# Residue-ordered values stored a second time, fewer loads per head pair, and near tables built by VectorE in a decoder layer

## The diff under test

The projections store the values a second time, ordered by residue, into a new DRAM tensor `vf_d`: four transfers after each of the 32 blocks. `VF` is then loaded in one transfer a piece. The loads of the first two pairs, and the first tables, are asked for one dense head later. The near tables `TT3` are ordered by VectorE (`tn`) in two steps a pair, each with two strided copies, a memset and three plain copies; GpSimd keeps the keys and the far tables in two parts.

```diff
-for _k, _tile in enumerate([("b", 0, 0), ("b", 0, 0), ("b", 1, 0), ("b", 2, 0), ("b", 2, 0), ("b", 3, 0), ("b", 4, 0)]):
+for _k, _tile in enumerate([("b", 1, 0), ("b", 1, 0), ("b", 2, 0), ("b", 2, 0), ("b", 3, 0), ("b", 3, 0), ("b", 4, 0)]):
     bring(_tile, ("lp", 0, _k))
-for _k, _tile in enumerate([("b", 4, 0), ("b", 5, 0), ("b", 6, 0), ("b", 6, 0), ("b", 7, 0), ("f", 0, 0), ("f", 0, 2)]):
+for _k, _tile in enumerate([("b", 5, 0), ("b", 5, 0), ("b", 6, 0), ("b", 6, 0), ("b", 7, 0), ("f", 0, 0), ("f", 0, 2)]):
     bring(_tile, ("lp", 1, _k))
...
-bring(("b", 0, 0), ("lt", 0))
+bring(("b", 1, 0), ("lt", 0))
...
-for _k in range(3):
+for _k in range(2):
     bring(("b", 5 + _k, 0), ("tp", 0, _k))
+    bring(("b", 6 + _k, 0), ("tn", 0, _k))
     for _p in range(3):
         bring(("n", _p, 1 + _k), ("tp", _p + 1, _k))
+        bring(("n", _p, 2 + _k), ("tn", _p + 1, _k))
...
+    vf_d = scratch("vf_d", [4, 32 * 8, 16 * 130])
...
-                            q.wait_ge(la_in[load % 2], 16 * 17 * (load // 2 + 1))
+                            q.wait_ge(la_in[load % 2], 48 * (load // 2 + 1))
                         if kind == "f":
-                            q.wait_ge(tp_done, 3 * load + 2)
+                            q.wait_ge(tp_done, 2 * load + 2)
...
-                    q.wait_ge(tp_done, 3 * load + (3 if kind == "n" else 2))
+                    q.wait_ge(*((tn_done, 2 * load + 2) if kind == "n" else (tp_done, 2 * load + 2)))
...
+                elif k == "tn":
+                    _, pair, hd = t
+                    P = PA[pair % 2]
+                    q.wait_ge(lt_in[pair % 2], LT_NEED * (pair // 2 + 1))
+                    near = P["nr3"][:, hd, :].rearrange("p (d a r) -> p d r a", a=8, r=16)
+                    T = P["TT3"][:, hd, :]
+                    n0 = 2 * (2 * pair + hd)
+                    for slot, d0, n in ((0, 0, 3), (7, 1, 2)):
+                        e.tensor_copy(out=T[:, slot * 128:(slot + n) * 128].rearrange("p (d r a) -> p d r a", r=16, a=8),
+                                      in_=near[:, d0:d0 + 2 * n - 1:2]).then_inc(tn_tmp, 1)
+                    e.memset(T[:, 768:896], 0.0)
+                    q.wait_ge(tn_tmp, n0 + 2)
+                    e.tensor_copy(out=T[:, 384:768], in_=T[:, 0:384])
+                    e.tensor_copy(out=T[:, 1408:1536], in_=T[:, 896:1024])
+                    e.tensor_copy(out=T[:, 1152:1408], in_=T[:, 896:1152]).then_inc(tn_done, 1)
...
         def gp_tables(q, e, pair, part):
...
-            else:
-                e.memset(P["TT3"][:, :, 768:896], 0.0)
-                for hd in range(2):
-                    near = P["nr3"][:, hd, :].rearrange("p (d a r) -> p d r a", a=8, r=16)
-                    for slot, d0, n in ((0, 0, 3), (3, 0, 3), (7, 1, 2), (9, 1, 2), (11, 1, 1)):
-                        tt = e.tensor_copy(out=P["TT3"][:, hd, slot * 128:(slot + n) * 128].rearrange("p (d r a) -> p d r a", r=16, a=8),
-                                           in_=near[:, d0:d0 + 2 * n - 1:2])
-                tt.then_inc(tp_done, 1)
...
-                for a in range(8):
-                    src = bass.AP(va_d.tensor, ((pair * 128 + a) * 32 + 16 * half) * 130, [[130, 16], [8 * 32 * 130, 16], [1, 130]])
-                    e.dma_start(out=P["VF"][a:128:8, half, :, :], in_=src).then_inc(la_in[i], 16)
+                e.dma_start(out=P["VF"][:, half].rearrange("p r d -> p (r d)"),
+                            in_=vf_d[pair][128 * half:128 * half + 128, :]).then_inc(la_in[i], 16)
...
-                elif k == "va" and t[2] == 3:
-                    s = t[1]
-                    for bb, uu in va_use[s]:
-                        q.wait_ge(free[bb], uu + 1)
+                elif k == "va":
+                    _, s, j, b, u = t
+                    q.wait_ge(free[b], u + 1)
                     q.wait_ge(va_one, s + 1)
-                    e.dma_start(out=va_d[:, :, 4 * s:4 * s + 4, :].rearrange("a p n d -> p a n d"), in_=VaS[s % 2]).then_inc(va_out[s % 2], 16)
+                    for pair in range(4):
+                        dst = bass.AP(vf_d.tensor, (pair * 32 + 4 * s + j) * 128 * 130, [[130, 16], [16 * 130, 8], [1, 130]])
+                        e.dma_start(out=dst, in_=VaS[s % 2][:, pair, j, :]).then_inc(va_out[s % 2], 16)
+                    if j == 3:
+                        e.dma_start(out=va_d[:, :, 4 * s:4 * s + 4, :].rearrange("a p n d -> p a n d"), in_=VaS[s % 2]).then_inc(va_out[s % 2], 16)
...
-        LT_NEED = 16 * 2 * 9
+        LT_NEED, VA_OUT = 16 * 2 * 9, 16 * 17
```

More of the change, by code:

```diff
@@ L508, in build_program @@
         lk_in = [sem(f"lk_in{i}") for i in range(2)]
-        tp_done = sem("tp_done")
+        tp_done, tn_tmp, tn_done = sem("tp_done"), sem("tn_tmp"), sem("tn_done")
         s_full, e_done, ma_done, mb_done, pv_done = sem("s_full"), sem("e_done"), sem("ma_done"), sem("mb_done"), sem("pv_done")
@@ L1158, in dve_p @@
                     if s >= 2:
-                        q.wait_ge(va_out[s % 2], 16 * (s // 2))
+                        q.wait_ge(va_out[s % 2], VA_OUT * (s // 2))
                     dst = VaS[s % 2][:, :, j, :].rearrange("p a (h d) -> p a h d", d=65)[:, :, :, 0:64]
@@ L1414, in gp_tables @@
             q.wait_ge(lt_in[pair % 2], LT_NEED * (pair // 2 + 1))
[L1415 to L1424, removed]
-            else:
-                e.memset(P["TT3"][:, :, 768:896], 0.0)
-                for hd in range(2):
-                    near = P["nr3"][:, hd, :].rearrange("p (d a r) -> p d r a", a=8, r=16)
-                    for slot, d0, n in ((0, 0, 3), (3, 0, 3), (7, 1, 2), (9, 1, 2), (11, 1, 1)):
-                        tt = e.tensor_copy(out=P["TT3"][:, hd, slot * 128:(slot + n) * 128].rearrange("p (d r a) -> p d r a", r=16, a=8),
-                                           in_=near[:, d0:d0 + 2 * n - 1:2])
-                tt.then_inc(tp_done, 1)
+            q.wait_ge(lk_in[pair % 2], 32 * (pair // 2 + 1))
+            if pair:
+                q.wait_ge(s_full, far_end[pair - 1] + 1)
+            for b0 in (16 * part, 16 * part + 8):
+                e.tensor_copy(out=r3(KF3.rearrange("p r c -> p (r c)"), 8).rearrange("p (r b) a -> p b r a", b=32)[:, b0:b0 + 8],
+                              in_=P["K"].rearrange("p (b r a) -> p b r a", r=16, a=8)[:, b0:b0 + 8])
+            c0 = 64 * part
+            f0 = P["fr3"][:, :, 256 * part:256 + 128 * part].rearrange("p h (i a) -> p h i a", a=16)[:, :, :, 0:8]
+            e.tensor_copy(out=P["TF4"][:, part, :, c0:128].rearrange("p h (i a) -> p h i a", a=8), in_=f0).then_inc(tp_done, 1)
         def gp_a(q, e):
@@ L1488, in stage_1_over @@
             for i in range(2):
-                q.wait_ge(va_out[i], 64)
+                q.wait_ge(va_out[i], 4 * VA_OUT)
                 q.wait_ge(vb_out[i], 64)
@@ L1601, in sp_a @@
                     if pair >= 2:
-                        q.wait_ge(tp_done, 3 * (pair - 1))
+                        q.wait_ge(tp_done, 2 * (pair - 1))
+                        q.wait_ge(tn_done, 2 * (pair - 1))
                     load_tables(q, e, pair)
```

## The computation

```python
def reference(x, ...):                       # x: (4, 4096, 1024)
    xn = rms_norm(x, norm_mix_g)
    qa, ka, va, c_q, c_kv, k_rope = split(xn @ w_in)
    # head group A: 8 heads of 64; branches (window, dilation) (128,1), (512,4), (2048,16)
    # query t attends in a branch to keys t - d*j, j = 0..w/d, logits + T5 bias of the distance
    out_a = dilated_attention(rms_norm(qa), rms_norm(ka), va, rel_bias)
    # head group B: 8 heads, dense causal softmax over low-rank queries, keys and values
    out_b = causal_block_attention(qb, kb, vb)
    h = x + concat(out_a, out_b) @ w_o
    return h + square(relu(rms_norm(h) @ w_ff1)) @ w_ff2
```

## Where the time went without the edit

| what | value |
|---|---|
| time, median of 3 runs | 1517.6 us (1517.22 to 1520.08) |
| the profiled execution: its own time, and its span | 1519.35 us, 1517.8 us |
| spans of the eight cores | 1499.1 to 1517.8 us |
| busy share of the span: TensorE, ScalarE, VectorE, GpSimd | 84%, 49%, 37%, 22% |
| 0 to 430 us: TensorE, ScalarE busy; granted clock | 339.9, 235.4 us; 0.97 |
| 470 to 580 us: TensorE, ScalarE busy; granted clock | 80.5, 77.0 us; 0.80 |
| 580 to 765 us: TensorE, ScalarE, VectorE, GpSimd busy; granted clock | 125.6, 108.5, 125.5, 116.8 us; 0.77 |
| 765 to 1010 us: TensorE, ScalarE busy; granted clock | 219.2, 207.3 us; 0.97 |
| waits of SyncE's queue in the first 450 us, summed | 363.9 us |

### One profiled run, no edit

The page is one execution under the profiler, slowest core; times in us unless marked ns, Lnnn a source line. Parts: engine busy times, 40 slices in busy tenths (PEclk is TensorE's granted clock), DMA queues, the critical chain, the costliest instruction groups (busy, mean ns, idle before and its releaser), DMA issues.

```text
span 1517.8 us, 23095 instructions; the slowest of 8 cores (1499.1 to 1517.8 us)
## 1 busy us (share of the span) xinstructions
PE 1276.9 (84%) x7064; PEld 604.1 (40%) x7064; DVE 559.0 (37%) x938; ACT 737.9 (49%) x1357; POOL 333.8 (22%) x344
## 2 busy tenths in 40 slices
PE   0988878889875678666699999688899999999998
PEld 0444444444432334333333333244444444444444
DVE  5544455554521136776611211135431330321321
ACT  2556566465545677555599999622320220310310
POOL 4152151331500135677221101122100000000000
PEclk9999999999987777777799999899999999999999
DMA  9925424332266632652385655099902102002001
GB/s 176 195 82 141 127 71 131 96 98 62 43 140 128 135 86 53 141 119 65 83 139 109 116 110 101 18 212 273 208 2 75 37 1 83 28 15 70 29 28 56
DMA packets 110359, 147.31 MB, mean 97 GB/s; under 512 B 39040, under 2 KB 83072, under 8 KB 109472
## 3 DMA queue, kind: packets, MB, share of 16 engines
q1 hardware_dynamic: 60096, 89.41, 20.6%
q0 software_dynamic: 25248, 26.06, 12.0%
q10 hardware_dynamic: 24896, 30.37, 8.7%
HBM read 130.03 MB, written 41.70 MB: 113 GB/s over the span
## 4 chain that ended last, share of the span: by engine, by line
PE 64%; ACT 8%; DMA 8%; issue 5%; DVE 4%; POOL 4%; SPq 3%; ACTq 2%; DVEq 0%; POOLq 0%
PE pp L902 15%; PE pp L912 15%; PE pp L833 9%; PE pp L868 8%; DMA h_d<-arena 4%; PE pp L700 4%; PE pp L686 4%; ACT arena L1052 3%; PE pp L708 3%; POOL arena L1430 2%; PE pp L772 2%; SPq L1522 1%; PE pp L675 1%; ACT arena L956 1%; PE pp L667 1%
## 5 line engine op out<-in xcount | busy, mean ns | idle before, releaser
L1052 ACT ACTIVATE arena<-pp,arena 128x1024 bf16<-128x1024 f32 (+7 forms) x384 | 296.9, 917 | 68.5 <-issue 36.4
L833 PE MATMUL pp<-arena 96*128 96x512 bf16 (+3 forms) x640 | 190.5, 366 | 52.1 <-ACT arena L1052 40.6
L1076 ACT ACTIVATE arena<-pp 128x512 f32<-128x512 f32 x128 | 76.4, 597 | 315.5 <-PE pp L902 313.8
L902 PE MATMUL pp<-arena 128*128 128x512 bf16 x1024 | 223.6, 381 | 0.0
L912 PE MATMUL pp<-arena 128*128 128x512 bf16 x1024 | 221.7, 379 | 0.0
L868 PE MATMUL pp<-arena 128*65 128x512 bf16 (+3 forms) x640 | 192.9, 371 | 14.0 <-DVE arena L1268 12.6
L1408 POOL TENSOR_TENSOR arena<-arena 64x512 bf16<-64x512 f32 x64 | 88.4, 1382 | 367.6 <-DMA arena<-rd_d 361.2
L902 PEld LDWEIGHTS pp<-arena 128*128 128x128 bf16 x1024 | 100.7, 98 | 122.0 <-issue 2.5
L912 PEld LDWEIGHTS pp<-arena 128*128 128x128 bf16 x1024 | 100.2, 98 | 120.8
L1312 DVE TENSOR_TENSOR arena<-arena 128x512 bf16<-128x512 f32 x128 | 88.6, 693 | 136.7 <-ACT arena L1076 136.7
L833 PEld LDWEIGHTS pp<-arena 96*128 96x128 bf16 x640 | 52.1, 100 | 167.0 <-issue 154.0
(11 more groups left out here) (143 smaller groups left out, 1454.2 us busy)
## 6 DMA issues: line engine op xcount, KB each, us to landing
arena<-xr SPq DMA_DIRECT2D x48, 512.0 KB, 6.3
arena<-w_ff POOLq DMA_DIRECT2D x16, 1024.0 KB, 17.4
arena<-rd_d SPq DMA_DIRECT2D x32, 256.0 KB, 3.9
h_d<-arena SPq DMA_DIRECT2D x16, 512.0 KB, 8.8
arena<-h_d SPq DMA_DIRECT2D x16, 512.0 KB, 3.5
out<-arena SPq DMA_DIRECT2D x16, 512.0 KB, 2.7
va_d<-arena SPq DMA_DIRECT2D x8, 520.0 KB, 5.0
vb_d<-arena SPq DMA_DIRECT2D x8, 520.0 KB, 8.1
```

Source lines behind the costliest of these rows:

```text
L833: mm = e.matmul(pairs[p][:, lo * 128:hi * 128], lhsT=P["K"][:, n * 128:(n + 1) * 128], rhs=P["Q"][:, lo * 128:hi * 128], start=True, stop= ...
L902: mm = e.matmul(ps[b], lhsT=W13[:, kk, f * 128:(f + 1) * 128], rhs=hnT4[:, c, kk, :], start=(kk == 0), stop=(kk == 7))
L1052: e.activation(out=pf[:, i0 * 128:1024], in_=pairs[p][:, i0 * 128:1024], func=AF.Exp, scale=rkB3[:, n, h:h + 1]).then_inc(e_done, 1)
L1076: e.activation(out=rl[n % 2], in_=ps[b], func=AF.Relu).then_inc(free[b], 1)
```

## A guess before measuring

The path ending last was taken to hold ScalarE's first-load wait and issuing, then GpSimd's near tables among the pairs. Gains 13 + 10 + 17 less 3 for the projections made 37 us: 1481 us, range 1461 to 1506.

## Measured

The edit saved 0.98% of the run time.

The changed kernel is faster by 1.0%: the ratio to the kernel before is 0.9902, 95% interval 0.9872 to 0.9931. Of its five executions two had a die at a lower granted clock and are left out; the other three took 1499.9 to 1504.6 us. The profiled execution took 1502.96 us, its span is 1501.4 us. Forecast were 37 us; measured are about 15.

The account below looks back on a forecast made before the run.

Parts of the forecast that it names:

- three places that were named: Attention's start, first dense tiles and pairs, each with something on the path that ends last; 13, 10 and 17 us claimed.
- The wait at the start of the attention: Attention's start: pair loads asked a head later cover ScalarE's 17.4 us wait, the store only some 4 us later; 13 us.
- The issuing in the dense tiles: First dense tiles: ScalarE sets the pace, fewer load issues save 17 us, TensorE's lower clock takes part back; 10 us.
- The near tables: Pairs: output scaling no longer behind near tables in GpSimd's queue, VectorE orders them at about 1.6 us a step; 17 us net.
- The projections: Projections: 128 more SyncE issues, at most 0.78 us each, 100 us against 363.9 us of waiting; 3 us added.
- The feared 50 us: Projections: extra stores in SyncE's in-order queue hold back x loads and staging buffers; 50 us, time 1531 us; no separate chance.

## Looking back

### Why the prediction was wrong

Faster was right, and the main cause of the measured outcome is one of the three places that were named: ScalarE issues 8 loads of the residue-ordered values in place of 64. With the eight transfers a piece put back alone, the changed kernel took 1520.6 us in place of 1503.0, no less than the kernel before. But 37 us were forecast and about 15 came, less than half, because two of the three gains were not there.

**The wait at the start of the attention, forecast at 13 us: lost.** The reasoning was that the extra stores delay the last store of the dense values by 4 us and that a head of exponentials covers that. They delayed its issue by 10.4 us (448.8 to 459.2 at the median of the cores) and its landing by 9.5 (464.3 to 473.7 on the slowest cores), so ScalarE's wait only moved one head on: 14.1 us before, 11.0 after on those cores, and the second of the dense heads ended 3.3 us later than before. This is the step that failed. The mechanism behind it was right: in the kernel before, with the loads asked for one head later and nothing else changed, the stretch from the first exponential to the end of the second head took 29.7 us in place of 39.1, and the time fell from 1515.9 to 1509.9. What was mis-sized is the delay by the last strip's stores. The forecast counted eight of them, the late ones; but there are sixteen, and at 0.60 us for a median issue they come to 9.6 us, nearly all of the 10.4. Eight stand ahead of the loads of the dense heads in SyncE's queue and eight behind them, so both the loads and the store come later. Once its issue starts the store takes as long to land as before, 13.0 us against 13.3. With those stores taken out of the last strip the wait fell to 2.9 us and the time to 1491.3. With the same stores issued by GpSimd the store of the dense values left 8.0 us sooner but landed under 3 us sooner, behind full transfer engines, and the time stayed at 1502.1. Taking the issues off the queue was not enough while the bytes stayed in that strip; as GpSimd's queue also cuts the stores into other packets, how much of the wait is issue and how much packets stays open.

**The issuing in the dense tiles, forecast at 10 us: 14.2.** The 28 issues of 0.62 us that go there are 17 us, and TensorE at its lower clock was to give part of it back. It hardly did: putting the eight loads back cost 16.0 us from the second to the eighth head and 4.1 in the pairs, where little was expected. TensorE's mean granted clock between those heads, as a share of full speed, rose from 0.81 before to 0.86 and was 0.78 with the eight loads put back. In this stretch, where ScalarE sets the pace, nearly every microsecond of issuing came back; in the pairs, where as much issuing went, about a quarter.

**The near tables, forecast at 17 us: none that the time shows.** The two pieces of 14.4 and 13.0 us on the chain were taken as price of the tables. They were a link, but another path is nearly as long: with the tables put back on GpSimd the pairs took 170.5 us in place of 168.9 and the time was the same, 1503.0 us. Before, GpSimd held 26% of the chain that ended last there. In the changed kernel it holds nothing of the pairs' chain, its wait for the denominators (85.3 us in place of 47.1) included; the chain runs over TensorE's products, ScalarE's exponentials and VectorE, and is hardly shorter. VectorE, 123 us busy of the pairs' 174 before, has the copies added (133.8 of 169 on the slowest core of the changed kernel), and a step of them took about 2.5 us where 1.6 were counted. Of the 5.4 us that the pairs won the loads make 4.1.

**The projections, forecast at 3 us more.** TensorE's last product there is 1.4 us later and the first exponential 4.4. Averaged over the stage SyncE had the time for 128 more issues, as argued; in the last strip it had none. The 0.78 us that were to be the most for an issue were not (the longest took 2.94), but together the issues took 83 us, under the 100 counted. The feared 50 us did not come.

### What to carry to other kernels

Price transfers on an engine by the stretch they are issued in, not by that engine's idle time over the stage: sixteen such stores cost nothing that showed one strip earlier, and 11.7 us at the seam between two stages. When a wait is to be covered by asking later, look whether the same change delays what is waited for. And a long piece on the chain is worth what the next-longest path leaves of it: see which path ends last without it before counting it.

### What was not expected of the hardware

A single issue can take several times its usual time: in the changed kernel the median issue of a residue store took 0.598 us and the longest 2.942 (one line, 128 issues), and with the last strip's residue stores issued by GpSimd the one issue of the dense values' store behind them took 2.98 us on core 3, against 0.53 at the median of that line. Full transfer engines do not explain it. The issue of 2.942 us, on core 6, fell where they were 11% busy (stretch, its length, busy us of PE, PEld, DVE, ACT, POOL, granted clock, share of the transfer engines, GB/s):

```profile
293.90:296.90 3.00, 3.00 (x23) 1.69 (x21) 1.14 (x1) 0.78 (x2) 2.61 (x4) 1.00 0.11 22
```

Over all cores the residue stores issued at a share above 0.95 took 0.63 us on average (322 of them), those below 0.2 took 0.64 (349). What does lengthen an issue stays open.

The added stores cost more time on the transfer engines than their own packets. By the page's queues, before:

```profile
q1 hardware_dynamic: 60096, 89.41, 20.6%
...
q10 hardware_dynamic: 24896, 30.37, 8.7%
```

and after (packets, MB, share of 16 engines' span):

```profile
q1 hardware_dynamic: 78528, 93.67, 27.1%
...
q10 hardware_dynamic: 8640, 30.36, 7.5%
```

SyncE's queue (q1) has 18,432 packets more and 94 us more of packet time (27.1% of 1501.4 against 20.6% of 1517.8); ScalarE's (q10) has 16,256 fewer and saves 19 us. Sorted by size (medians over the cores), only some 32 us of the 94 are the new stores' 16,384 packets of 260 bytes. Loading pieces of that size took 25 us before, and the median packet 19 ns in either direction, so storing them is little dearer than loading them. Most of the rest is other transfers of the same queue that slowed: the store of the block-ordered values, issued right behind the residue stores, took 44 us of packet time in place of 15 (it lands in 14.0 us in place of 5.0 at the median), and x loads land in 8.6 us in place of 6.3. The Trainium skill, page "DMA: Bandwidth & Descriptors", section "Specifications", gives 512 bytes as the least transfer for full rate. The packets agree in direction: 260 bytes in 19 ns are 14 bytes per ns, 4,096 bytes in 159 ns are 26. No run here varied the size of these pieces.
